# Delta rule scan: the in-chunk inverse without products of its own, grown in transposed form over four of its five levels

## The edit

The strict products on TensorE, their bank and their copies go. `strict` is now a copy (four of 64x256 per pair instead of two of 128x256) of the raw product's own block, taken from the bank that `prod` is read from. Its orientation is the transpose, so the transposed inverse `turned` grows over levels 1 to 4. GpSimd's first values go to a tile `first`, in eight adds of half the width, and VectorE turns them into `turned` before the first half product (`turn_first`); level 1 has no turn after it, as `first` serves its upper product. The last level makes the plain inverse: its turn is wider (`turned` to `inv`, 512 columns, and two of 64x256), and its half product and copy have 64 columns per matrix instead of 32. The sum of `add_rest` is made in place in `pulled`. The masks of the second direction are loaded first in the stage and waited for before its first turn.

```diff
 def _(pe):
-                def strict_products(b, lane):
...
-                    for j, q in both:
-                        last = nc.tensor.matmul(bank(STRICT)[part(q), at(lane, j)], queries(s)[part(q), j, q, :],
-                                                keys(s)[part(q), j, q, :], start=True, stop=True)
-                    last.then_inc(strict_ready, 1)
...
                 def half_product(b, n):
                     if n == 1:
-                        pe.wait_ge(strict_read, 2 * (b + 1))
-                        pe.wait_ge(level0_ready, 4 * (b + 1))
-                    if b or n > 1:
+                        pe.wait_ge(strict_copied, 4 * (b + 1))
+                        pe.wait_ge(first_turned, b + 1)
+                        if b:
+                            pe.wait_ge(upper_merged, TOP * b)
+                    else:
                         pe.wait_ge(upper_merged, TOP * b + n - 1)
                     for lane, jj in fours:
                         for q, r in quarters:
-                            last = nc.tensor.matmul(pair_bank(q, lane, jj)[part(r)], strict_t[part(q), b % 2, lane, 2 * jj + r, :],
-                                                    changed(own_inverse(b, lane, 2 * jj + r, q), direction(b), n), start=True, stop=True)
+                            now = turned_inverse(lane, 2 * jj + r, q)
+                            last = nc.tensor.matmul(pair_bank(q, lane, jj, width(n))[part(r)], strict[part(q), b % 2, lane, 2 * jj + r, :],
+                                                    changed(now, 1 - direction(b), n) if n < TOP else now, start=True, stop=True)
                     last.then_inc(half_ready, 1)
...
                 def upper_product(b, n):
-                    pe.wait_ge(lower_turned, TOP * b + n)
+                    if n == 1:
+                        pe.wait_ge(level0_ready, 8 * (b + 1))
+                    else:
+                        pe.wait_ge(lower_turned, (TOP - 1) * b + n - 1)
...
-                def copy_strict(b, lane):
-                    s = 2 * b + lane
-                    act.wait_ge(strict_ready, s + 1)
+                def copy_strict(b, lane, q):
+                    act.wait_ge(products_read, 2 * (2 * b + lane) + q + 1)
                     if b >= 2:
                         act.wait_ge(half_ready, TOP * (b - 1))
-                    nc.scalar.copy(strict_t[:, b % 2, lane], narrow(bank(STRICT)[:, lane * HALF:(lane + 1) * HALF])).then_inc(strict_read, 1)
+                    nc.scalar.copy(strict[part(q), b % 2, lane], paired(bank(TURN + q))[part(q), :, part(q)]).then_inc(strict_copied, 1)
...
+                def turn_first(b):
+                    dve.wait_ge(level0_ready, 8 * (b + 1))
+                    nc.vector.transpose(turned[:, 0].rearrange("p l j n -> p (l j) n"), first[:, 0].rearrange("p l j n -> p (l j) n"))
+                    for q in range(2):
+                        last = nc.vector.transpose(turned[part(q), 1].rearrange("p l j n -> p (l j) n"),
+                                                   first[part(1 - q), 1].rearrange("p l j n -> p (l j) n"))
+                    last.then_inc(first_turned, 1)
+
                 def turn_inverse(b, n):
...
+                    if n == TOP:
+                        if b >= 2:
+                            dve.wait_ge(u_summed, 2 * (b - 1))
+                        nc.vector.transpose(inv[:, b % 2].rearrange("p s l j n -> p (s l j n)"), turned[:, :, :, :, :].rearrange("p s l j n -> p (s l j n)"))
+                    else:
+                        nc.vector.transpose(lower[:, 0], here[:, 0])
...
                     merge_upper(b, 5)
                     if ahead:
-                        turn_inverse(b + 1, 1)
+                        turn_first(b + 1)
```

More of the change, by code:

```diff
@@ L1568, in stage_rwkv_scan @@
     products_ready = p.semaphore("r_products_ready")
-    strict_ready = p.semaphore("r_strict_ready")
     products_read = p.semaphore("r_products_read")
-    strict_read = p.semaphore("r_strict_read")
+    strict_copied = p.semaphore("r_strict_copied")
+    first_turned = p.semaphore("r_first_turned")
     level0_ready = p.semaphore("r_level0_ready")
@@ L1600, in stage_rwkv_scan @@
         prod = sb("prod", [P, 2, 2, 2, J, 2 * C])
-        strict_t = sb("strict_t", [P, 2, 2, J, C])
+        strict = sb("strict", [P, 2, 2, J, C])
         inv = sb("inv", [P, 2, 2, 2, J // 2, C])
+        first = sb("first", [P, 2, 2, J // 2, C])
+        turned = sb("turned", [P, 2, 2, J // 2, C])
         lower = sb("lower", [P, 2, J, C])
-        half = sb("half", [P, 2, J, C // 2])
-        rest, pulled = sb("rest", [P, J, C]), sb("pulled", [P, 2, J, C])
+        half = sb("half", [P, 2, J, C])
+        pulled = sb("pulled", [P, 2, J, C])
         k_tok = sb("k_tok", [P, 2, J, P])
@@ L1620, in stage_rwkv_scan @@
             [P, 2 * J, C >> (n + 1), 1 << n])
-        identity = column(0, 5 + R_LEVELS).unsqueeze(1).broadcast_to([P, 2, J // 2, C])
-        PAIR, KEYS, TURN, STRICT, CHAIN, OUT = 0, (2, 5), 3, 5, 6, 7
+        identity = column(0, 5 + R_LEVELS).broadcast_to([P, J // 2, C])
+        PAIR, KEYS, TURN, CHAIN, OUT = 0, (2, 5), 3, 6, 7
         bank = lambda b: p.psum[:, b, :]
@@ L1631, in stage_rwkv_scan @@
         own_inverse = lambda b, lane, j, q: inv[part(q), b % 2, (j % 2) ^ q, lane, j // 2, :]
-        pair_bank = lambda which, lane, jj: bank(PAIR + which)[:, four(lane, jj) * P:four(lane, jj) * P + C // 2]
-        pair_banks = p.psum[:, PAIR:PAIR + 2, :].rearrange("p r (f n) -> p (r f) n", n=P)[:, :, 0:C // 2]
+        turned_inverse = lambda lane, j, q: turned[part(q), (j % 2) ^ q, lane, j // 2, :]
+        pair_bank = lambda which, lane, jj, width=C // 2: bank(PAIR + which)[:, four(lane, jj) * P:four(lane, jj) * P + width]
+        pair_banks = lambda width=C // 2: p.psum[:, PAIR:PAIR + 2, :].rearrange("p r (f n) -> p (r f) n", n=P)[:, :, 0:width]
+        width = lambda n: C if n == TOP else C // 2
+        by_slot = lambda a: a.rearrange("p s l j n -> p s (l j) n")
         with nc.Block() as block:
@@ L1684, in behind @@
                         load_next_part(n - BEFORE_NEXT)
+                sp.dma_start(own[:, 1], p.dram["const_rwkv"][:, R_MASKS:2 * R_MASKS]).then_inc(turned_masks_loaded, 16)
                 for s in range(R_EARLY, 4):
@@ L1689, in _ @@
                 load_values(sp, v_late[:, :, 0:V_FIRST - R_EARLY_TOKENS], v_dram, R_EARLY_TOKENS, V_FIRST, v_rest_loaded)
-                sp.dma_start(own[:, 1], p.dram["const_rwkv"][:, R_MASKS:2 * R_MASKS]).then_inc(turned_masks_loaded, 16)
                 for b in range(B):
@@ L1723, in _, with products @@
             def _(pe):
-                def strict_products(b, lane):
+                def products(b, lane):
                     s = 2 * b + lane
@@ L1727, in strict_products @@
                     if s:
-                        pe.wait_ge(strict_read, s)
-                    if lane == 0 and b >= 2:
-                        pe.wait_ge(keys_copied, 2 * (b - 1))
-                    for j, q in both:
-                        last = nc.tensor.matmul(bank(STRICT)[part(q), at(lane, j)], queries(s)[part(q), j, q, :],
-                                                keys(s)[part(q), j, q, :], start=True, stop=True)
-                    last.then_inc(strict_ready, 1)
-                def products(b, lane):
-                    s = 2 * b + lane
-                    if s:
                         pe.wait_ge(products_read, 2 * s)
+                        pe.wait_ge(strict_copied, 2 * s)
                     if lane == 0 and 0 < b <= WINDOWS:
@@ L1751, in turn_keys @@
                             pe.wait_ge(keys_copied, 2 * b - 1)
-                        if lane == 1:
-                            pe.wait_ge(strict_read, min(2 * (b + 2), N))
+                        if lane == 1 and b:
+                            pe.wait_ge(keys_copied, 2 * b)
                         for j in range(J):
@@ L1768, in turn_v @@
                     pe.wait_ge(products_read, 4 * (w + 1))
+                    pe.wait_ge(strict_copied, 4 * (w + 1))
                     for j in range(J):
@@ L1797, in solve_chunk @@
                     for j, q in both:
-                        last = nc.tensor.matmul(bank(CHAIN)[part(q), at(1, j)], own_inverse(b, lane, j, q), rest[part(q), j, :],
+                        last = nc.tensor.matmul(bank(CHAIN)[part(q), at(1, j)], own_inverse(b, lane, j, q), pulled[part(q), lane, j, :],
                                                 start=True, stop=True)
@@ L1841, in upper_product @@
                         for q, r in quarters:
-                            last = nc.tensor.matmul(pair_bank(q ^ r, lane, jj)[part(q)], lower[part(r), q ^ r, four(lane, jj), :],
-                                                    half[part(r), q, four(lane, jj), :], start=True, stop=True)
+                            near = inv[part(r), b % 2, 0, lane, jj, :] if n == TOP else first[part(r), 0, lane, jj, :]
```

(66 more changed lines are left out.)

## The program it belongs to

```python
def rwkv_scan(inputs, S):
    def step(S, xs):
        r, v, kk, w, k, a = xs
        sa = jnp.einsum('bhvk,bhk->bhv', S, -kk)
        S = S * w[:, :, None, :] + sa[..., None] * (kk * a)[:, :, None, :] + v[..., None] * k[:, :, None, :]
        return S, jnp.einsum('bhvk,bhk->bhv', S, r)

    S, ys = lax.scan(step, S, tuple(jnp.moveaxis(t, 2, 0) for t in inputs))
    return jnp.moveaxis(ys, 0, 2), S
```

## The kernel as it stood

| | us |
|---|---|
| median of 3 runs (lowest to highest) | 2455.89 (2454.08 to 2461.22) |
| the profiled execution: time, span | 2456.63, 2454.8 |
| PE, PEld busy over the span | 2294.7, 1417.6 |
| DVE, ACT, POOL busy over the span | 1320.0, 794.4, 251.0 |
| first and last half product of the scan (L1833) | 925.3 to 1300.4 |
| window 1165 to 1205: PE, DVE, ACT, POOL busy of 40 | 33.55, 29.91, 12.94, 10.30 |

### Profiler output for the unedited kernel

The page is one execution under the profiler, slowest core; times in us unless marked ns, Lnnn a source line. Parts: engine busy times, 40 slices in busy tenths (PEclk is TensorE's granted clock), DMA queues, the critical chain, the costliest instruction groups (busy, mean ns, idle before and its releaser), DMA issues. The chain is left out here.

```text
span 2454.8 us, 50670 instructions
## 1 busy us (share of the span) xinstructions
PE 2294.7 (93%) x22140; PEld 1417.6 (58%) x22140; DVE 1320.0 (54%) x2181; ACT 794.4 (32%) x1533; POOL 251.0 (10%) x280
## 2 busy tenths in 40 slices
PE   6999999999989988888887998999998999999898
PEld 4444456666644447887784443444685666756443
DVE  3320335553348756777774454555395666667514
ACT  4121222224455653443232222110101445465411
POOL 0000000000002211111221102341100000000000
PEclk8999999999989998999999998999999999999999
DMA  8100122122056654433325422111122100000233
GB/s 332 60 19 7 43 78 76 63 66 73 19 154 145 172 155 112 118 94 95 90 61 196 138 98 76 47 47 34 69 104 80 36 27 27 28 18 10 96 97 117
DMA packets 131866, 207.29 MB, mean 84 GB/s; under 512 B 15629, under 2 KB 95245, under 8 KB 128062
## 3 DMA queue, kind: packets, MB, share of 16 engines
q1 hardware_dynamic: 118398, 154.74, 20.2%
q0 software_dynamic: 13248, 49.32, 7.0%
HBM read 154.01 MB, written 50.01 MB: 83 GB/s over the span
## 5 line engine op out<-in xcount | busy, mean ns | idle before, releaser
L737 PE MATMUL psum<-arena,shared 128*128 128x512 f32 (+1 forms) x864 | 328.3, 524 | 1.5 <-PEq L223 1.5
L2861 PE MATMUL psum<-arena,second_shared 128*128 128x512 f32 (+1 forms) x640 | 282.3, 568 | 11.1 <-PEq L3682 6.4
L737 PEld LDWEIGHTS psum<-arena,shared 128*128 128x128 f32 x864 | 156.9, 191 | 108.5 <-issue 101.5
L2861 PEld LDWEIGHTS psum<-arena,second_shared 128*128 128x128 f32 x640 | 112.4, 195 | 77.0 <-issue 71.8
L1243 PE MATMUL psum<-shared,arena 128*128 128x512 f32 x320 | 150.0, 618 | 0.0
L2247 PE MATMUL psum<-shared,fin_mix 128*128 128x512 f32 x320 | 143.4, 601 | 2.9 <-POOL fin_mix L2380 2.9
L2247 PEld LDWEIGHTS psum<-shared,fin_mix 128*128 128x128 f32 x320 | 59.8, 192 | 75.0 <-issue 71.5
L1243 PEld LDWEIGHTS psum<-shared,arena 128*128 128x128 f32 x320 | 60.3, 196 | 73.3 <-issue 72.9
L841 ACT ACTIVATE shared<-psum 128x512 f32<-128x512 f32 (+1 forms) x48 | 25.2, 525 | 216.2 <-PE psum L737 216.2
L1842 PE MATMUL psum<-r_half,r_lower 64*64 64x32 f32 x3200 | 78.6, 225 | 13.5 <-issue 11.2
L1903 ACT COPY r_half<-psum 128x256 f32<-128x256 f32 x100 | 37.3, 373 | 162.0 <-PE psum L1833 161.7
(11 more groups left out here) (457 smaller groups left out, 4257.6 us busy)
## 6 DMA issues: line engine op xcount, KB each, us to landing
arena<-scratch_operands SPq DMA_DIRECT2D x152, 128.0 KB, 2.7
shared<-in_l_w_in SPq DMA_DIRECT2D x22, 512.0 KB, 4.0
scratch_spill<-shared POOLq DMA_DIRECT2D x16, 640.0 KB, 3.2
second_shared<-in_l_w_in SPq DMA_DIRECT2D x20, 512.0 KB, 3.9
scratch_operands<-arena POOLq DMA_DIRECT2D x14, 640.0 KB, 8.3
scratch_operands<-arena POOLq DMA_DIRECT2D x28, 320.0 KB, 11.3
shared<-in_l_mod_w SPq DMA_DIRECT2D x8, 1024.0 KB, 9.4
t_matrix<-in_transform SPq DMA_DIRECT2D x8, 1024.0 KB, 4.9
```

Of the source, the lines that this page charges most:

```text
L737: last = nc.tensor.matmul(p.psum[:, FILL + f % BANKS, 0:width], weight[:, q % PIECES, k, :], hT[:, k, at:at + width], start=(k == 0), stop ...
L2861: last = nc.tensor.matmul(bank[:, 0:width], w[:, kk, :], hT[:, kk, first:first + width], start=(kk == 0), stop=(kk == KT - 1))
```

## A guess before measuring

Each pair was taken as bound by a chain of short links, not one engine's sum. (1.8 - 0.5) x 19 seams = +25 us, lowered to +20 us for the turning of v: 2476 us, range 2461 to 2489.

## Timing with the edit

Change in run time: +1.0%.

The changed kernel took 2480.35 us (2477.66 to 2483.11, 4 runs) against 2454.98 us (2448.06 to 2461.22, 4 runs) of the kernel before: ratio 1.0104, 95% interval 1.0074 to 1.0135, so about 25 us slower. Run once more beside the experiments it came to 1.0109 (1.0086 to 1.0132). The profiled execution took 2482.31 us, with a span of 2480.5.

What follows compares the result with a forecast made beforehand.

Steps and rivals of the forecast that it cites:

- The sum that was first written, +25 us: Whole kernel: seam growth of 1.8 us less 0.5 us for removed products, times 19 seams, gives +25 us.
- the turning of v: At seams in the first half it fills TensorE, so the loss is somewhat less: +20 us instead of +25 us.
- The seam grows by 1.8 us: Between pairs, from the fifth level's turn to the next first half product: about 1.8 us longer a pair.
- The turn is as forecast: First turn, now between GpSimd's adds and the half product: three transposes, 0.45 + 0.89 = 1.34 us.
- The wider transpose of the fifth level: At the seam, the fifth level's first transpose is twice as wide: about +0.43 us, pushing reads and adds back.
- eight of half the width: GpSimd's first adds at the seam: eight narrow for four wide ones cost perhaps 0.1 us more.
- The wider half product and copy of the fifth level hide: Fifth level: some +0.4 us of wider half product and copy lies beside the seam and should hide.
- The removal of the strict products gives 0.3 to 0.6 us a pair: Levels 1 and 3: two groups of about 0.47 us of TensorE's queue go, winning 0.3 to 0.6 us a pair.
- The bound by the half copy: Upper product after a removed strict group: only some 0.3 us can be won before the half's copy sets its start.
- The start of the stage is about even: Start of the stage: it loses one strict group and gains one turn, about even.

## Looking back

### Why the prediction was right

The change puts the first turn, 1.34 us of VectorE, into the chain at each of the 19 seams between pairs; that wait is the main cause of the 25 us. With the half product made to read the unturned tile (the same work on other values), so that the turn ran beside it, the changed kernel took 2453.0 us, ratio 1.0003 to the kernel before. With nothing but this wait added to the kernel before, it took 2469.62 us, ratio 1.0074, some 17 of the 25 us. The adds of half width are the second cause, and the two don't simply add up: with four wide adds for the eight the changed kernel took 2466.96 us.

Point by point:

- *2476 us, range 2461 to 2489.* 2480.35 us was measured. The sum that was first written, +25 us, was the better one; 5 us were taken off it because the turning of v would fill TensorE at the seams of the first half, and that was not borne out: the first ten seams grew by 1.8 us each and the last nine by 2.0, some 2 us in all.
- *The seam grows by 1.8 us.* It grew from 3.96 to 5.94 us in the median, 36.6 us in all. The turn is as forecast, 0.45 + 0.89 us. The wider transpose of the fifth level was sized at +0.43 us and took +0.27 (0.71 us for 512 columns, 0.45 for 256). The adds were the worst sized term: eight of half the width were put at +0.1 us a pair, and the last four take 2.03 us where two wide ones took 1.53. The kernel with wide adds took some 10 to 13 us less than the changed one, of which 9 us are read in the seams.
- *The wider half product and copy of the fifth level hide.* They do at most seams: at one of the changed kernel the fifth level's merge was over at 1231.79 us, and the adds for which the first turn waits only at 1232.95. At two of the 19 seams of one profile the merge ended 1.1 us behind the adds, and those seams took 6.8 and 6.9 us; in the other profile there was none.
- *The removal of the strict products gives 0.3 to 0.6 us a pair.* This step was not confirmed, and that the total fits is in part luck. The rest of the pair did shrink by 0.5 us, but this can't be credited to the removal: the kernel before, with only the wait added and all its strict products, shows 11.2 us less rest too. Putting the products back cost 2 to 3 us in the changed kernel, within the intervals, and about 5 us where the turn ran beside, with intervals that overlap: 0.1 to 0.25 us a pair, less than forecast. The bound by the half copy fits what the first level shows (with the products its upper product starts 0.11 us later in the median, its merge 0.2 us), and the third level is 0.16 us longer with them; but the first level's gain was no longer visible at the end of level 2. What the prediction left out are stops of TensorE in the middle of groups in which no wait stands. Those in the half and upper products sum to 17.3 us before, 14.3 with the wait added, 12.6 and 9.0 in two profiles of the changed kernel, and 7.1 with the products back in it. They are as large as the gain looked for, and they sit at other matmuls once TensorE's instructions are others, so the worth of the removal stays open, and so does which work catches up behind a longer seam.
- *The start of the stage is about even.* The first merge came 1.7 us later in one profile and 2.9 us in the other. This is no more than the spread: it came 0.25 us earlier than before in the changed kernel with wide adds and 2.6 us later in the kernel before with the wait added, whose start is the same. About even can stand.
- *Not foreseen: the clock.* In the scan TensorE's granted clock averaged 0.92 instead of 0.97. The falls that followed a seam are worth some 4 to 7 us, a rough estimate from pairs with and without one, and may be why the kernels with the turn beside (0.95) and with wide adds (0.95) gave back more than their links in the seam. They are no full account of the loss: the kernel before with the wait added lost 17 us at 0.98.

Two pages of the Trainium skill bear on the mis-sized terms. "VectorE: DVE Perf Modes", in its section on the TRN2 errata, says that VectorE's operations on SBUF carry a fixed cost per instruction besides the time per element; the trace agrees, as twice the columns cost 0.71 us and not 0.90. "Perfetto Trace Analysis", section "GPSIMD Engine Instruction", advises to time GpSimd by the spacing of starts and not by the reported spans; the trace agrees here as well, as the four adds of 451 ns each fill 2.03 us, not 1.80.

### What to carry to other kernels

A helper operation that ran beside the chain cost nothing that the time showed here (ratio 1.0003). The same operation put in front lengthened each seam by 1.2 us of its 1.34, of which the time as a whole showed three quarters (17 of 23 us). Removing work of the busiest engine repays that only as far as the chain waited for this work. Before an operation is cut into more, narrower ones, take its time for half the width from a trace: four adds of 64x128 took 2.03 us where two of 64x256 took 1.53. And a gain at one link counts only when the next merge point of the chain shows it too.

### What the hardware showed that was not expected

The granted clock of the scan (925 to 1300 us) was 0.97 before, 0.92 in both profiled executions of the changed kernel, 0.95 with the turn beside it and 0.98 in the kernel before with the added wait. One-microsecond windows behind one seam of the changed kernel (columns: window, its length, busy time and instructions of PE, PEld, DVE, ACT and POOL, granted clock, DMA share, GB/s):

```profile
1235.00:1236.00 1.00, 0.91 (x45) 0.80 (x40) 0.38 (x1) 0.65 (x2) 0.12 (x1) 1.00 0.00 0
1236.00:1237.00 1.00, 1.00 (x50) 1.00 (x44) 0.64 (x2) 0.00 (x0) 0.61 (x1) 0.74 0.47 148
1237.00:1238.00 1.00, 1.00 (x43) 1.00 (x39) 0.95 (x3) 0.73 (x2) 0.00 (x0) 0.50 0.50 123
1238.00:1239.00 1.00, 1.00 (x28) 0.94 (x26) 0.50 (x2) 0.37 (x1) 0.00 (x0) 0.50 0.05 8
1239.00:1240.00 1.00, 1.00 (x24) 1.00 (x21) 0.51 (x2) 0.00 (x0) 0.00 (x0) 0.56 0.41 131
1240.00:1241.00 1.00, 1.00 (x42) 0.89 (x40) 0.52 (x2) 0.00 (x0) 0.00 (x0) 1.00 0.00 0
```

TensorE had stood idle for 2.27 us at this seam, until 1234.43. Two microseconds after it had started again the clock went to 0.50, the lower of its two levels (1.2 GHz), for some 3.5 us, with TensorE busy all the while. Such a fall, of 3.4 us or more, came within 4 us behind 7 of the 19 seams in each profile of the changed kernel. In the first, all six seams with 2.07 us of idle time or more were among them and one of the 13 shorter ones; in the second only two of the five seams over 2 us were, so idle time at the seam is not the whole condition. In the kernel before with the added wait, no one-microsecond window of the scan from the second pair on was below 0.9. From the half product to the second merge the pairs with a fall took 7.0 us on average and those without 6.4 (7.1 and 6.1 in the second profile), so seven falls cost 4 to 7 us. Six pairs have such a fall in one of these two profiles and not in the other, and there they took 0.2 to 2.0 us longer, 1.0 on average. Other falls, four in the first profile and two in the second, lie deeper in the pairs and are not in this estimate. From its second pair to its last merge the kernel before has two falls. One began 1.5 us behind a stop of 1.54 us in the middle of an upper product, the other 2.0 us into such a stop of 2.45 us. A third stop, of 2.09 us, had none behind it. What brings the falls about stays open.

TensorE also stops in the middle of groups in which no wait stands. In the kernel before, the upper product of one pair stood still for 2.45 us between two of its matmuls:

```profile
1211.43 0.52 PE L1842 MATMUL psum<-r_half,r_lower 64*64 64x32 f32 x18
...
1214.40 0.54 PE L1842 MATMUL psum<-r_half,r_lower 64*64 64x32 f32 x10 [2.45 <-issue]
```

Nothing in the profile says what it waited for. But most such stops are no chance events. Here is one of the kernel before, and then one of the kernel before with the added wait:

```profile
1060.29 0.52 PE L1842 MATMUL psum<-r_half,r_lower 64*64 64x32 f32 x21
1062.34 0.36 PE L1842 MATMUL psum<-r_half,r_lower 64*64 64x32 f32 x9 [1.54 <-issue]
...
1067.32 0.52 PE L1842 MATMUL psum<-r_half,r_lower 64*64 64x32 f32 x21
1069.38 0.36 PE L1842 MATMUL psum<-r_half,r_lower 64*64 64x32 f32 x9 [1.54 <-issue]
```

Both stand in front of the same matmul. Of the 14 stops over 0.5 us in the half and upper products of the kernel before, 11 stand in front of the same matmul in the kernel with the added wait, which has the same instructions of work. Of the 12 and 9 in the two profiles of the changed kernel, 6 agree. Between the changed kernel and the one with the strict products put back, none does. So where TensorE stops goes with the place in its instructions, an edit that adds or removes some moves the stops, and their sum (7.1 to 17.3 us in these kernels) changes with it. The lengths differ from one execution to the next (0.90 and 1.50 us at one place of the changed kernel), which is likely a part of the 6 us by which the rest of the same kernel didn't repeat.
